# Two-layer GLA / RWKV-7 hybrid trunk: moving the head norms' inverse roots, scaling and splits to other places in the chunk loop

### Which function is being tuned?

```python
def _gla_chunked(q, k, v, log_a, s0):
...
    def step(s, inp):
...
        scores = jnp.where(causal, jnp.einsum('bhtk,bhsk->bhts', q_e, k_e), 0.0)
        o = jnp.einsum('bhts,bhsv->bhtv', scores, vc) + jnp.einsum('bhtk,bhkv->bhtv', q_e, s)
...
def _rwkv7_scan(r, w, k, v, a_vec, b_vec, s0):
    def step(s, inp):
        rt, wt, kt, vt, at, bt = inp
        sa = jnp.einsum('bhvk,bhk->bhv', s, at)
        s = s * wt[:, :, None, :] + sa[..., None] * bt[:, :, None, :] + vt[..., None] * kt[:, :, None, :]
        y = jnp.einsum('bhvk,bhk->bhv', s, rt)
        return s, y
...
def _token_mixers(h, s_gla, s_rwkv, shift_prev, p, l):
...
    o_gla = o_gla * lax.rsqrt(jnp.mean(o_gla * o_gla, axis=-1, keepdims=True) + NORM_EPS) * p['gla_norm_w'][l]
    o_gla = o_gla.reshape(bsz, seq, GLA_V) * jax.nn.silu(gg.astype(f32))
...
    mu = jnp.mean(y, axis=-1, keepdims=True)
    var = jnp.mean(jnp.square(y - mu), axis=-1, keepdims=True)
    y = ((y - mu) * lax.rsqrt(var + RWKV_GN_EPS)).reshape(bsz, seq, RWKV_C)
    y = y * p['rwkv_ln_w'][l] + p['rwkv_ln_b'][l]
    bonus = jnp.sum(rh * kh * p['rwkv_r_k'][l], axis=-1, keepdims=True) * vh
    y = (y + bonus.reshape(bsz, seq, RWKV_C)) * g

    mixed = jnp.concatenate([o_gla, y], axis=-1).astype(h.dtype)
    out = jnp.einsum('blc,cd->bld', mixed, p['w_out'][l])
```

### What was edited?

In iteration `i` even, ScalarE now takes the logarithm of `y`'s variance and both inverse roots at the end of the iteration, behind its copies of level 4; before, the logarithm stood behind level 3, and the inverse roots stood early in the next, odd iteration, behind the copy of `Z1`. VectorE scales at the end of the even iteration, behind level 5, in place of the middle of the odd one. GpSimd multiplies by the gates in the even iteration. The splits move from the middle of the following even iteration to the end of the odd one on both engines. Iteration 7 keeps its splits, its logarithms and its `o` root where they were. One semaphore is merged into another.

```diff
 # semaphores
-DV_C = ["yc"]
-DV_Y = ["yn0", "yn1", "yn2", "yn3"]
+DV_Y = ["yc", "yn0", "yn1", "yn2", "yn3"]
...
 # GpSimd
                 for i in range(-1, LAST):
                     start_inverse(i + 1)
-                    if i >= 1 and i % 2 == 1:
+                    if i >= 0 and i % 2 == 0:
                         finish_o(i // 2)
-                        if i >= 3:
+                        if i >= 2:
                             finish_y(i // 2 - 1)
...
 # ScalarE
                     m, cc, w = group_y(g)
-                    ac.wait_ge(dv_c, nth(DV_C, m, "yc"))
-                    if g > 0:
-                        ac.wait_ge(dv_y, nth(DV_Y, m - 1, "yn3"))
+                    ac.wait_ge(dv_y, nth(DV_Y, m, "yc"))
...
                         copy_back(i, "Z1", Z1[:, :, :], zb[:, 256:512])
-                    if i >= 1 and i % 2 == 1:
-                        rstd_o(i // 2)
-                        if i >= 3:
-                            rstd_y(i // 2 - 1)
                     if po_ is not None and j < LAST:
                         square_o(po_)
-                    if i >= 2 and i % 2 == 0:
-                        mixed_o(i // 2 - 1)
-                        if i >= 4:
-                            mixed_y(i // 2 - 2)
                     copy_tokens(j)
...
                     if i == LAST - 1:
                         mixed_o(i // 2)
                         mixed_y(i // 2 - 1)
-                    elif py is not None:
-                        log_y(py)
                     step(pe_g, PE_G, j, "out")
...
                     copy_powers(j, 0, 4)
                     copy_powers(j, 1, 4)
+                    if py is not None and i < LAST - 1:
+                        log_y(py)
                     if i == LAST - 1:
                         log_o(po_)
+                    if po_ is not None:
                         rstd_o(po_)
+                    if py is not None and i < LAST - 1:
+                        rstd_y(py)
+                    if i >= 1 and i % 2 == 1 and i < LAST - 1:
+                        mixed_o(i // 2)
+                        if i >= 3:
+                            mixed_y(i // 2 - 1)
...
 # VectorE
                     if py is not None:
                         centre(py)
-                    if i >= 1 and i % 2 == 1:
-                        scale_o(i // 2)
-                        if i >= 3:
-                            scale_y(i // 2 - 1)
-                    if i >= 2 and i % 2 == 0:
-                        mixed_o(i // 2 - 1)
-                        if i >= 4:
-                            mixed_y(i // 2 - 2)
                     for k in (2, 3, 4):
...
                     add_power(j, 0, 5)
                     add_power(j, 1, 5)
+                    if po_ is not None:
+                        scale_o(po_)
                     if i == LAST - 1:
-                        scale_o(po_)
                         dv.wait_ge(silu_done, (l + 1) * NP)
...
+                    elif py is not None:
+                        scale_y(py)
+                    if i >= 1 and i % 2 == 1 and i < LAST - 1:
+                        mixed_o(i // 2)
+                        if i >= 3:
+                            mixed_y(i // 2 - 1)
```

More of the change, by code:

```diff
@@ L321, in program @@
         pe_g, ac_g, dv_g = sem("pe_g"), sem("ac_g"), sem("dv_g")
-        pe_y, ac_y, dv_c, dv_y, po_y = sem("pe_y"), sem("ac_y"), sem("dv_c"), sem("dv_y"), sem("po_y")
+        pe_y, ac_y, dv_y, po_y = sem("pe_y"), sem("ac_y"), sem("dv_y"), sem("po_y")
         pe_e, ac_e, dv_e, o_last = sem("pe_e"), sem("ac_e"), sem("dv_e"), sem("o_last")
@@ L1002, in post_squares_o @@
                     elif g > 0:
-                        pe.wait_ge(dv_c, nth(DV_C, l * N_Y + g - 1, "yc"))
+                        pe.wait_ge(dv_y, nth(DV_Y, l * N_Y + g - 1, "yc"))
                     e.matmul(pb[:, 0:n], mean128[:, :], SQ[:, 1, 0:n], start=True, stop=True).then_inc(pe_o, 1)
@@ L1988, in centre @@
                     e.scalar_tensor_tensor(out=R[:, 0:4, cc], in0=pair3(pb[:, 0:NP * w], w), scalar=-1.0,
-                                           in1=R[:, 0:4, cc], op0=ALU.mult, op1=ALU.add).then_inc(dv_c, 1)
+                                           in1=R[:, 0:4, cc], op0=ALU.mult, op1=ALU.add).then_inc(dv_y, 1)
                 def scale_o(g):
```

### Where does the old version spend its time?

The page is one execution under the profiler, slowest core; times in us unless marked ns, Lnnn a source line. Parts: engine busy times, 40 slices in busy tenths (PEclk is TensorE's granted clock), DMA queues, the critical chain, the costliest instruction groups (busy, mean ns, idle before and its releaser), DMA issues.

```text
span 1686.5 us, 40380 instructions
## 1 busy us (share of the span) xinstructions
PE 1642.1 (97%) x18045; PEld 1578.2 (94%) x18045; DVE 934.5 (55%) x1414; ACT 660.7 (39%) x995; POOL 557.8 (33%) x293
## 2 busy tenths in 40 slices
PE   7999999989999999999999999999899999999997
PEld 6999988869999999999999998887799999999997
DVE  4669545555566405665546884465556661266643
ACT  5444345553433213333253533555443331233323
POOL 5434311114344333443333432021134433334331
PEclk9999999999999999999999999999899999999999
DMA  5222210002323322223222222000132233232331
GB/s 150 63 75 76 65 40 4 4 2 82 88 75 88 103 73 75 83 81 104 81 74 75 76 76 58 10 4 3 33 88 78 86 94 94 64 88 77 102 88 57
DMA packets 218861, 115.38 MB, mean 68 GB/s; under 512 B 9332, under 2 KB 216450, under 8 KB 218690
## 3 DMA queue, kind: packets, MB, share of 16 engines
q1 hardware_dynamic: 218610, 112.79, 23.5%
q10 hardware_dynamic: 80, 0.02, 0.0%
HBM read 109.27 MB, written 3.53 MB: 67 GB/s over the span
## 4 chain that ended last, share of the span: by engine, by line
PE 94%; ACT 2%; DVE 2%; issue 1%; DMA 0%; POOL 0%; SPq 0%; DVEq 0%; ACTq 0%
PE ps L602 38%; PE ps L603 38%; PE ps L822 2%; PE ps L825 2%; PE ps L819 2%; PE ps L607 1%; PE ps L785 1%; PE ps L798 1%; PE ps L887 1%; PE ps L943 1%; PE ps L799 1%; PE ps L1004 1%; PE ps L879 1%; PE ps L717 1%; PE ps L961 1%
## 5 line engine op out<-in xcount | busy, mean ns | idle before, releaser
L529 POOL TENSOR_TENSOR wlo<-raw,whi 128x1024 fp32r<-128x1024 f32 (+1 forms) x188 | 508.5, 2705 | 861.7 <-ACT whi L1182 861.6
L1182 ACT ACTIVATE whi<-raw 128x1024 fp32r<-128x1024 f32 (+1 forms) x188 | 209.5, 1114 | 650.1 <-PE ps L603 650.1
L602 PE MATMUL ps<-xh,whi 128*128 128x288 f32 x1120 | 332.8, 297 | 4.2 <-DVE xl L1610 4.2
L603 PE MATMUL ps<-xh,whi 128*128 128x288 f32 x1120 | 331.0, 296 | 0.0
L602 PE MATMUL ps<-xl,whi 128*128 128x288 f32 x1120 | 330.2, 295 | 0.0
L603 PE MATMUL ps<-xl,whi 128*128 128x288 f32 x1120 | 329.0, 294 | 0.0
L602 PE MATMUL ps<-xh,wlo 128*128 128x288 f32 x1120 | 329.0, 294 | 0.0
L603 PE MATMUL ps<-xh,wlo 128*128 128x288 f32 x1120 | 328.9, 294 | 0.0
L602 PEld LDWEIGHTS ps<-xh,whi 128*128 128x128 f32 x1120 | 210.7, 188 | 6.2 <-issue 4.5
L603 PEld LDWEIGHTS ps<-xh,whi 128*128 128x128 f32 x1120 | 210.6, 188 | 0.2
L602 PEld LDWEIGHTS ps<-xh,wlo 128*128 128x128 f32 x1120 | 210.7, 188 | 0.0
(11 more groups left out here) (301 smaller groups left out, 3156.3 us busy)
## 6 DMA issues: line engine op xcount, KB each, us to landing
raw<-in_ffn_w_up SPq DMA_DIRECT2D x88, 512.0 KB, 3.8
raw<-in_w_in SPq DMA_DIRECT2D x52, 512.0 KB, 3.8
raw<-in_ffn_w_down SPq DMA_DIRECT2D x32, 704.0 KB, 4.5
raw<-in_w_out SPq DMA_DIRECT2D x16, 512.0 KB, 3.8
xin<-in_x_prompt SPq DMA_DIRECT2D x4, 512.0 KB, 6.7
out<-xin SPq DMA_DIRECT2D x8, 256.0 KB, 2.9
out<-RW SPq DMA_DIRECT2D x16, 64.0 KB, 2.2
g<-in_rwkv_g SPq DMA_DIRECT2D x2, 256.0 KB, 2.8
```

Of the source, the lines that this page charges most:

```text
L529: e.tensor_tensor(wlo[s][:, 0:width], raw[s][:, 0:width], whi[s][:, 0:width].bitcast(F32), ALU.subtract).then_inc(w_lo[s], 1)
L602: e.matmul(acc(out)[:, 0], lhsT, rhs[:, 0:HT], start=start, stop=stop)
L603: return e.matmul(acc(out)[:, 1], lhsT, rhs[:, HT:TOK], start=start, stop=stop)
L1182: e.activation(whi[s][:, 0:width], raw[s][:, 0:width], ACT.Copy).then_inc(w_hi[s], 1)
```

### How long did it take before?

| | before |
|---|---|
| median of 3 runs | 1688.88 us (1687.02 to 1690.78) |
| the profiled execution's own time | 1688.88 us |
| its span, and granted clock | 1686.5 us, 0.991 |
| TensorE busy | 1642.1 us (97%) |
| VectorE busy | 934.5 us (55%) |
| ScalarE busy | 660.7 us (39%) |
| GpSimd busy | 557.8 us (33%) |
| chain that ended last, by engine | PE 94%, ACT 2%, DVE 2%, issue 1% |
| waits of TensorE in 200 to 365 us, the chunk loop of layer 0 | largest: `add_z` 2.9, `square_y` 1.8, `copy_back` 1.5 in five, all one layer |
| longest `square_y` wait | 1.8 us, once, ahead of a mean of squares (L1013) |

### What was predicted before the run?

The chunk loop was taken as bound by TensorE's in-order chain, fed by ScalarE and VectorE. Per layer 2.4 + 2.8 + 2.8 + 0.5 - 1.0 is 7.5, less 1 is 6.5; 13 us for two layers: 1701.5 us, 1694 to 1708.

### Faster or slower?

The edit cost 1.1% of the run time.

| | before | after |
|---|---|---|
| median | 1689.22 us (1687.02 to 1690.78) | 1707.21 us (1706.42 to 1708.10) |
| ratio | | 1.0107, interval 1.0090 to 1.0126 |
| span of the profiled execution, mean granted clock | 1686.5 us, 0.991 | 1706.6 us, 0.987 |
| TensorE busy | 1642.1 us | 1650.7 us |
| VectorE, ScalarE, GpSimd busy | 934.5, 660.7, 557.8 us | 932.9, 659.0, 557.7 us |

The change made the kernel 18.0 us slower. VectorE, ScalarE and GpSimd are as busy as before. Of the 20.1 us between the two profiled spans TensorE's busy time has 8.6, so the time went into TensorE's waits and into slower products.

A forecast was written before the change was run, and what follows sets the result against it.

The forecast's parts named there:

- ScalarE's burst: End of iteration 2: logarithm, table load and roots end near 272.5, so the carried product's copy starts 1.8 us late.
- VectorE behind it: End of iteration 2: scaling `o` (0.75 us) and `y` (1.88) comes ahead of `add_z`, making `mask_inverse` 2.4 us late.
- VectorE is worse: The claim that VectorE's scaling delays `mask_inverse` by 2.4 us, against 1.8 us for ScalarE's copy.
- Iterations 4, 6 and 0: Ends of even iterations: 2.8 us each in 4 and 6, where `y` is twice as wide; perhaps 0.5 in 0.
- Odd iterations: They give back about 0.3 us each, since ScalarE was barely in time there; 1.0 us per layer in the sum.
- Iteration 7: Relieved of roots and scaling, it may save 1 us per layer of its wait for `square_y`.
- even share: Loss per layer at the ends of even iterations: 2.4 + 2.8 + 2.8 + 0.5 us.
- odd share: Gain per layer in the odd iterations: 1.0 us, taken off the loss.

### Why was the prediction right in direction and within its range, and wrong on the odd iterations?

The prediction said 13 us slower, 1694 to 1708 us; the change made it 18.0 us slower, 1707.21 us, ratio 1.0107 (1.0090 to 1.0126), at the upper end of the range. (13 us on top of 1688.88 are 1701.9 us, not the 1701.5 that was written.)

**The main cause.** ScalarE's logarithm, table load and two roots at the end of iterations 2, 4 and 6 stand ahead of the copy of the carried product, for which TensorE waits before the next `gram`. With only the splits and these roots moved, the kernel took 1698.92 us, ratio 1.0062 (1.0047 to 1.0077); with only the splits moved, 1689.14, ratio 1.0005 (0.9996 to 1.0013). That is about 10 of the 18 us. The other 8 or so come from GpSimd: its product for `o` now runs beside VectorE's scaling of `y` just when `add_z`, for which TensorE waits behind `gram`, is held up by that scaling. With the gate products put back into the odd iteration the changed kernel took 1698.42 us; with the products kept there but the one for `o` behind the two for `y`, 1698.01.

In what follows a stretch is the time from the start of `mask_inverse`, the VectorE step behind `gram` and `add_z`, in one iteration to its start in the next, and its growth is taken against the kernel before, from one profiled execution of each.

**ScalarE's burst: right.** The prediction let the copy of the carried product start 1.8 us late, from a table load of 1.28 us, roots of 0.63 and 0.40 and a logarithm of 0.4. It started 2.2 us later, of which 0.6 us was delay from earlier iterations.

**VectorE behind it: right in the kernel as it stands, but the price was misread.** For iteration 2 a delay of `mask_inverse` of 2.4 us was forecast, because scaling `o` and `y` now comes ahead of it, and the stretch grew by 2.13 us in layer 0 and 1.95 in layer 1. The forecast used 1.88 us for scaling `y`. That was the price beside GpSimd's product, which ran next to the scaling in the kernel before as well, where it cost nothing that the stretches show. Alone the same four operations take 0.87 us (1.13 in place of 2.17 for the wider group). At 0.87 the scaling fits in while `gram` waits for the copy anyway, so the step "VectorE is worse" holds only with GpSimd beside it.

The Trainium skill, "GPSIMD Engine Reference", Specifications, says that GpSimd shares its SBUF interfaces with VectorE and contends with VectorE instructions that have two inputs in SBUF. The trace agrees: the scaling reads two tiles in SBUF and goes from 0.87 to 1.88 us.

**Iterations 4, 6 and 0: somewhat too large.** 2.8 us was forecast for the ends of 4 and 6 and 0.5 for that of 0. Measured in the two layers: 2.74 and 2.63, 1.80 and 2.03, 0.07 and -0.13. Per layer the even iterations cost 6.6 us, not 8.5.

**Odd iterations: wrong sign; this is the step that failed.** They were to give back 0.3 us each, since ScalarE, rid of the roots, had barely been in time there. They gave back nothing: with only the splits and roots moved, the stretches behind iterations 3 and 5 changed by -0.09 to 0.05 us. In the changed kernel these stretches lost 0.40 and 2.91 us in layer 0, 1.69 and 1.56 in layer 1, 6.6 in all. Three of those four hold a stretch in which the granted clock was down to 1.2 GHz. It fell after TensorE had waited twice in a row, in layer 0 for 1.68 us on the copy and 0.99 on `add_z`, with some products between. Such a pair did not always bring the clock down: it fell behind three of six, and stayed up behind one of the same two lengths. With GpSimd's product away from the scaling little but the first wait is left, and the clock stayed at 2.4 GHz through both loops. When products whose results nobody reads filled part of these waits, the clock held too, and the four stretches lost 1.9 us instead of 6.6.

The Trainium skill, "TensorE: Matmul & The Clock Gate", section "The HAM clock gate", says that the array runs at half rate by default and that activity releases it. The trace agrees: 16 products of `solve_z1` took 1.12 us in the low stretch and 0.68 with the waits filled.

**Iteration 7: almost no gain.** It was to save 1 us a layer of TensorE's wait for `square_y`. That wait did shrink, from 1.8 to 1.0 us, but from the last `mask_inverse` to the copy of the last `Z1` the time went only from 23.64 us (338.70 to 362.34) to 23.55 (349.30 to 372.85) in layer 0, and from 23.98 to 23.59 in layer 1.

So an even share 2 us a layer too large partly hid an odd share that was wrong by 4 us a layer; that the time still fell inside the range is in part luck. What stays open is how the 8 us from GpSimd's product divide between longer waits and lower clock. Against the kernel with the gate products put back, the stretches are 3.9 us longer behind the even iterations (13.3 less 9.4) and 5.4 behind the odd ones (6.6 less 1.2). But with the waits filled and the clock up the kernel took 1704.85 us (1701.87 to 1707.87), which the spread does not part from 1707.21 (1706.42 to 1708.10).

### What carries over to other kernels?

Work beside a chain is hidden only where its engine has a pause before the chain next needs it: look at what stands behind a place in each engine's queue, not at how busy the engine is. A duration read from a trace holds for what ran beside it; before moving an operation, look at what the other engines did meanwhile, and at whether that company comes along. When two short waits follow each other on TensorE, look at the granted clock behind them: here the iterations with slower products grew by as much as those with the waits (5.4 and 3.9 us), though the time of the whole kernel did not settle what the clock cost.

### What did the runs show of the hardware that was not expected?

- VectorE's scaling of 128x64 tiles with two inputs in SBUF took 0.87 us for four alone and 1.88 beside a GpSimd product; for 128x128 tiles 1.13 and 2.17. The masking of `gram`, with an input in PSUM, took 1.27 or 1.28 us for two, whether GpSimd's products ran beside it for 0.7 us of that time or for nearly all of it.
- The granted clock fell to 1.2 GHz after two waits of 1.68 and 0.99 us, products between them, in iteration 5 of both layers, and did not fall after two of the same lengths ahead of iteration 7 of layer 0. With GpSimd's product moved away from the scaling, single waits of 1.24 to 1.68 us at these places left it at 2.4 GHz each time.
